# Moving the core's own projection tiles from the convolution turns to the level steps and chunk links of a gated DeltaNet

### What does this kernel compute?

```
h = rms_norm(x, norm_w)
qkv_a, z_a, a_in, b_in, q_b, k_b, v_b, z_b, gate_a, gate_b = split(h @ w_in)
qkv_a = silu(causal_depthwise_conv(qkv_a, conv_w))          # 4 taps
q_a, k_a, v_a = split(qkv_a);  q_a, k_a = l2norm(q_a), l2norm(k_a)
# chunk_gated_delta_rule, per head and chunk:
L     = strict_lower((k * beta) @ k.T * decay)
t_inv = inverse(eye + L)
v_new = t_inv @ (v * beta) - (t_inv @ (k * beta * exp(g))) @ S
o     = (q * exp(g)) @ S + lower(q @ k.T * decay) @ v_new
S     = S * exp(g_last) + (k * exp(g_last - g)).T @ v_new
o_a = rms_norm(o) * silu(z_a);   y_a = o_a @ w_out_a
o_b = rms_norm(diff_attention(q_b, k_b, v_b)) * silu(z_b);   y_b = o_b @ w_out_b
y   = sigmoid(gate_a) * y_a + sigmoid(gate_b) * y_b
x   = x + y @ w_out
```

### Which lines change?

- The own tiles leave the turns. All 28 (4 query, 8 z, 16 gate) are now projected in three products with split weights; each of the two groups of level steps has 5 of them, each of the 16 chunks has one, cut in three parts that stand behind the three links, and 2 follow the last chunk. The float32 gate products and the sum `own_f` are gone.
- The key turns run by pairs of passes: all heads for the first 1024 tokens, then all heads for the others. So each key tile's weights are loaded and split twice (12 weight tiles for the turns where there were 8), and three columns (`halo`) carry the convolution over the seam.
- The preparations run one per turn, from turn 4 to turn 20, and take the keys from on-chip memory (`out_t`), not back from DRAM. The inversion of blocks starts at turn 13 and is nearly over by the turns' end.
- The diagonal blocks are gathered by DMA and no longer by ScalarE.

```
-CHAN_FIRST = (WIDTH, 0)
+CHAN_FIRST = (WIDTH, WIDTH + P)
...
+    order = [(i, 2 * half + g) for half in range(HALVES) for i in STREAMS for g in range(2)] + [(HEADS + i, g) for i in STREAMS for g in range(TG)]
+    for u, (tile, g) in enumerate(order):
+        turn = Turn()
+        turn.at, turn.tile, turn.group, turn.lead, turn.width, turn.mine = u, tile, g, 0, NB, False
+        turn.key = tile < HEADS
+        turn.weight = g // 2 * HEADS + tile if turn.key else HEADS + tile
+        turn.first = g % 2 == 0 if turn.key else g == 0
+        turn.halo = turn.key and g == 2
+        turn.saves = turn.key and g == 1
...
+    LEVEL_TILES = 5
+    CHUNK_TILE = {t: LEVEL_TILES + t if t < EARLY else 2 * LEVEL_TILES + t for t in range(TT)}
+    LATE_TILES = range(2 * LEVEL_TILES + TT, OWN_TILES)
+    first_tile = lambda g: g * (LEVEL_TILES + EARLY)
+    IN_TURN, OUT_TURN = {13: 0, 23: 1}, 22
+    SUBST_TURNS = {14: (0, 3), 15: (0, 3), 16: (0, 4), 17: (0, 4), 18: (0, 4), 19: (0, 4), 20: (0, 4), 21: (0, 4),
+                   24: (1, 3), 25: (1, 3), 26: (1, 3), 27: (1, 3), 28: (1, 3), 29: (1, 3), 30: (1, 3), 31: (1, 3)}
 
...
-        own_f = sb("own_f", [P, KT, OWN])
-        sq = own_f[:, 0:2 * NB // OWN, :].rearrange("p (m c) t -> p m (c t)", m=2)
...
+                for b in range(P // BLK):
+                    sp.dma_start(rows_in[quad(b), span(n, i), :], LT_u[quad(b), j % LT_RING, :, quad(b)]).then_inc(s_gath[j % LT_RING], 16)
...
+            def row_out(x):
+                r = x - QUERIES
+                act.wait_ge(s_mm, KV_TURNS + x + 1)
...
-            def gather(m):
-                n, i = m // HEADS, m % HEADS
-                act.wait_ge(s_lt, m + 1)
...
+            def event(x):
+                if query(x):
+                    start_taps(query(x))
+                if query(x - Q_SILU):
+                    activate(query(x - Q_SILU))
+                if query(x - Q_TURN):
+                    square(query(x - Q_TURN))
+                if x >= QUERIES:
+                    row_out(x)
+                if W_RING <= x + W_RING < OWN_TILES:
+                    split_w(KV_TILES + x + W_RING)
 
             def levels(g):
...
+                        copy(QT[:, i].rearrange("p j c t -> p (j c t)"), bankQ(i)).then_inc(s_qt, 1)
+                event(CHUNK_TILE[t] - 1)
...
+            write_out(kv(KV_TURNS - 3))
+            for p in range(KV_TILES + 1, KV_TILES + W_RING):
+                split_w(p)
+            place(0)
+            write_out(kv(KV_TURNS - 2))
+            event(0)
+            write_out(kv(KV_TURNS - 1))
             nc.vector.memset(S[:, :, :], 0.0).then_inc(s_state, 1)
-            nc.vector.tensor_scalar(neg_eg[:, :, :], k.eg[:, :, :], -1.0, None, ALU.mult).then_inc(s_neg, 1)
-            some_steps(1, AT_ONCE)
+            event(1)
+            some_steps(1, 3)
+            event(2)
+            some_steps(1, STEPS)
+            event(3)
+            blocks_out(1)
+            place(1)
             dve.wait_ge(s_wd, 16)
-            dve.wait_ge(s_neg, 1)
-            dve.wait_ge(s_state, 1)
+            dve.wait_ge(s_state, 2)
             for t in range(EARLY):
                 residual(t)
-                some_steps(1, SHARE)
+                event(CHUNK_TILE[t] - 1)
                 state(t)
-                if t == OUT_CHUNK:
-                    some_steps(1, STEPS)
-                    blocks_out(1)
-                if t == PLACE_CHUNK:
-                    place(1)
+            for x in range(first_tile(1) - 1, first_tile(1) + LEVEL_TILES - 1):
+                event(x)
             for t in range(EARLY, TT):
                 residual(t)
...
-                            keys(m)
+                    last = split3(nc, out, hi[:, c, :], lo[:, c, :], h_hi[g][:, c, :], h_lo[g][:, c, :], c == 0, c == KT - 1)
+                    if c == 2 and 0 <= u - DECAY_LAG < UNITS:
+                        decay(u - DECAY_LAG)
+                    if c == 4 and 0 <= u - KEY_LAG < UNITS:
+                        keys(u - KEY_LAG)
                 last.then_inc(s_mm, 1)
...
-            def gate(g, part):
-                p = len(tiles) + g
-                if part == 0:
-                    pe.wait_ge(s_w[p % RAW], (p // RAW + 1) * 16)
-                    if g < OWN_BANKS:
-                        pe.wait_ge(s_ownf, 1)
-                        pe.wait_ge(s_lt, UNITS)
-                    else:
-                        pe.wait_ge(s_tanh, g - OWN_BANKS + 1)
-                for c in range(part * KT // 2, (part + 1) * KT // 2):
-                    last = nc.tensor.matmul(ps_own[:, g % OWN_BANKS, 0:OWN], gate_raw(g)[:, c, :], own_f[:, c, :], start=c == 0, stop=c == KT - 1)
-                if part:
-                    last.then_inc(s_gmm, 1)
+            def own_tile(x, part=None):
+                p = KV_TILES + x
+                lead = LEAD if x < QUERIES else 0
+                out = ps_own[:, x % OWN_BANKS, 0:OWN + lead]
+                t = slice(NB - OWN - lead, NB)
+                hi, lo = weights(p)
+                for c in range(KT) if part is None else (range(0, 3), range(3, 6), range(6, KT))[part]:
+                    if c == 0:
+                        pe.wait_ge(s_wlo, p + 1)
+                        if x < OWN_BANKS:
+                            pe.wait_ge(s_lt, UNITS)
+                        elif x - OWN_BANKS < QUERIES:
+                            pe.wait_ge(s_conv, (KV_TURNS + x - OWN_BANKS + 1) * HALO)
+                        else:
+                            pe.wait_ge(s_row, x - OWN_BANKS - QUERIES + 1)
+                    last = split3(nc, out, hi[:, c, :], lo[:, c, :], h_hi[TG - 1][:, c, t], h_lo[TG - 1][:, c, t], c == 0, c == KT - 1)
+                if c == KT - 1:
+                    last.then_inc(s_mm, 1)
+                    if query(x - Q_TURN):
+                        transpose(query(x - Q_TURN))
 
             def level5_first(n):
                 j, g, k0 = level_bank(n), group(n), n % PER * PK
@@ -1383,7 +1385,7 @@
...
             def levels(g):
+                x = first_tile(g)
+                own_tile(x)
+                if g == 0:
+                    transpose(kv(KV_TURNS - 2))
                 for step in (level5_first, level5, level6_first, level6):
-                    for n in range(g * PER, (g + 1) * PER):
+                    for n in passes(g):
                         step(n)
-                    half()
+                    x += 1
+                    own_tile(x)
+                    if g == 0 and x == 1:
+                        transpose(kv(KV_TURNS - 1))
 
...
+                own_tile(CHUNK_TILE[t], 0)
...
+                own_tile(CHUNK_TILE[t], 1)
...
+                own_tile(CHUNK_TILE[t], 2)
...
-            for u in range(len(turns)):
-                project(turns[u])
-                if u >= LAG and turns[u - LAG].conv:
-                    transpose(turns[u - LAG])
-                for m in pair_of(turns[u]):
-                    gram(m)
-                if turns[u].value in GATE_TURNS:
-                    for part in range(2):
-                        gate(GATE_TURNS[turns[u].value], part)
-            for turn in turns[-LAG:]:
-                transpose(turn)
+            for u in range(KV_TURNS):
+                project(u)
+                if kv(u - LAG):
+                    transpose(kv(u - LAG))
+                if 0 <= u - KEY_LAG < UNITS:
+                    gram(u - KEY_LAG)
             levels(0)
             for t in range(EARLY):
                 state(t)
-                half()
             pe.wait_ge(s_S, EARLY * HEADS)
             levels(1)
             for t in range(EARLY, TT):
                 state(t)
+            for x in LATE_TILES:
+                own_tile(x)
             for i in STREAMS:
                 pe.wait_ge(s_on, i + 1)
                 for c in range(OT):

```

More of the change, by code:

```diff
@@ L580, in phase_chan_delta @@
     turns = []
[L581 to L612, removed]
@@ L613, in phase_chan_delta @@
-    assert all(sum(n for g, n in SUBST_TURNS.values() if g == x) == want for x, want in ((0, STEPS), (1, STEPS - AT_ONCE - SHARE * (EARLY - 1))))
+    order = [(i, 2 * half + g) for half in range(HALVES) for i in STREAMS for g in range(2)] + [(HEADS + i, g) for i in STREAMS for g in range(TG)]
[7 more added lines that the diff above has]
+        turn.saves = turn.key and g == 1
+        turns.append(turn)
@@ new lines, in phase_chan_delta @@
+    for x in range(QUERIES):
+        turn = Turn()
+        turn.at, turn.tile, turn.group, turn.lead, turn.width, turn.mine = KV_TURNS + x, x, None, LEAD, OWN, True
+        turn.key, turn.weight, turn.halo, turn.saves = False, KV_TILES + x, False, False
+        turns.append(turn)
+    norm_no = lambda turn: turn.at if turn.key else KEY_TURNS + turn.tile
+    normed = lambda turn: turn is not None and (turn.key or turn.mine)
+    tap_tile = lambda turn: turn.tile if turn.mine else turn.tile + HEADS
@@ new lines, in phase_chan_delta @@
```

(104 more changed lines are left out.)

684 lines of the change are left out of this document (305 added, 379 removed).

### What does the profiler show before the change?

One profiled execution on the slowest core, in us unless ns is written; L12 is line 12 of the kernel. 1 busy time (PEld: TensorE's weight loads), 2 busy tenths in 40 slices (PEclk: granted clock), 3 DMA queues, 4 the chain that ended last, 5 costly groups with the idle time before them and its releaser, 6 DMA issues. The chain is left out here.

```text
span 936.5 us, 14047 instructions; the slowest of 8 cores (921.4 to 936.5 us)
## 1 busy us (share of the span) xinstructions
PE 789.8 (84%) x5346; PEld 691.0 (74%) x5346; DVE 493.9 (53%) x1028; ACT 373.2 (40%) x822; POOL 170.1 (18%) x172
## 2 busy tenths in 40 slices
PE   3899999998499999886889998797898048985597
PEld 3899988887388888775778886697797026865596
DVE  3545444335347665524368658267045137897681
ACT  4646432223234433355665112232334135764440
POOL 1000004522101110214120011000001103335320
PEclk9999999999799999998999999699789556999799
DMA  6533332332524452344471664967520789887251
GB/s 189 192 116 121 73 124 68 91 90 78 149 66 118 106 137 74 85 127 127 143 208 61 174 185 139 255 176 192 148 52 1 127 155 208 190 198 253 93 178 46
DMA packets 156582, 124.35 MB, mean 133 GB/s; under 512 B 16225, under 2 KB 132449, under 8 KB 156513
## 3 DMA queue, kind: packets, MB, share of 16 engines
q1 hardware_dynamic: 156514, 123.44, 49.0%
HBM read 87.24 MB, written 36.18 MB: 132 GB/s over the span
## 5 line engine op out<-in xcount | busy, mean ns | idle before, releaser
L58 PE MATMUL ap_ps<-ap_w_hi,h_hi 128*128 128x260 f32 (+1 forms) x400 | 133.7, 334 | 4.0 <-DVE ap_w_lo L407 2.5
L60 PE MATMUL ap_ps<-ap_w_hi,h_lo 128*128 128x260 f32 (+1 forms) x400 | 130.8, 327 | 0.0
L59 PE MATMUL ap_ps<-ap_w_lo,h_hi 128*128 128x260 f32 (+1 forms) x400 | 130.4, 326 | 0.0
L1132 DVE SCALAR_TENSOR_TENSOR cd_acc<-cd_ps,taps,cd_acc 128x512 f32<-128x512 f32 (+2 forms) x96 | 72.0, 750 | 101.0 <-ACT cd_acc L951 98.8
L58 PE MATMUL cd_ps<-h_hi,cd_kv_hi 128*128 128x512 f32 x256 | 105.6, 413 | 8.3 <-DVE cd_kv_lo L1121 8.3
L60 PE MATMUL cd_ps<-h_hi,cd_kv_lo 128*128 128x512 f32 x256 | 101.3, 396 | 0.0
L59 PE MATMUL cd_ps<-h_lo,cd_kv_hi 128*128 128x512 f32 x256 | 100.9, 394 | 0.0
L58 PEld LDWEIGHTS ap_ps<-ap_w_hi,h_hi 128*128 128x128 f32 x400 | 76.8, 192 | 10.7 <-DVE ap_w_lo L407 2.9
L60 PEld LDWEIGHTS ap_ps<-ap_w_hi,h_lo 128*128 128x128 f32 x400 | 76.6, 192 | 6.4
L59 PEld LDWEIGHTS ap_ps<-ap_w_lo,h_hi 128*128 128x128 f32 x400 | 76.8, 192 | 5.9
L1376 PE MATMUL cd_ps_own<-cd_own_f,w_stage 128*128 128x256 f32 x256 | 67.7, 418 | 5.1 <-DMA w_stage<-in_w_in 5.1
(11 more groups left out here) (243 smaller groups left out, 1744.9 us busy)
## 6 DMA issues: line engine op xcount, KB each, us to landing
w_stage<-in_w_in SPq DMA_DIRECT2D x48, 512.0 KB, 5.5
ap_x_ring<-in_x SPq DMA_DIRECT2D x16, 512.0 KB, 4.0
k_s<-ap_x_ring SPq DMA_DIRECT2D x32, 256.0 KB, 2.8
a_s<-cd_out_t SPq DMA_DIRECT2D x32, 256.0 KB, 3.2
at_kk<-k_s SPq DMA_DIRECT2D x32, 256.0 KB, 8.5
v_s<-ap_v_out SPq DMA_DIRECT2D x16, 256.0 KB, 2.2
cd_K_u<-a_s SPq DMA_DIRECT2D x16, 256.0 KB, 3.0
kt_s<-cd_KT_u SPq DMA_DIRECT2D x16, 256.0 KB, 4.1
```

Source lines behind the costliest of these rows:

```text
L58: nc.tensor.matmul(out, w_hi, x_hi, start=first, stop=False)
L59: nc.tensor.matmul(out, w_hi, x_lo, start=False, stop=False)
L60: return nc.tensor.matmul(out, w_lo, x_hi, start=False, stop=last)
L1132: nc.vector.scalar_tensor_tensor(part, bank(turn, back, start), taps[:, tap_tile(turn), TAPS - 1 - back:TAPS - back], part, ALU.mult, ALU. ...
```

### What were the times without the change?

| what | value |
|---|---|
| time, median of 3 runs | 941.87 us (936.91 to 970.16) |
| the profiled execution's own time | 938.26 us |
| its span (slowest core, 3; the cores: 921.4 to 936.5) | 936.5 us |
| PE, DVE, ACT, POOL busy in the span | 84%, 53%, 40%, 18% |

### Did it help?

Change in run time: -4.6%.

The changed kernel took 898.23 us (median of 4; 892.49 to 903.73). Its ratio to the kernel before is 0.954, with a 95% interval of 0.946 to 0.962. In some executions of either kernel the cores of a die show a lower granted clock than the others and the time is longer; the ratios here leave these executions out. The profiled execution's slowest core has a span of 898.2 us; it had 936.5 us before.

The account below looks back on a forecast made before the run. The prediction took TensorE to bound the stage: 78 us less in the turns, about 33 more in the chain and some 3 of weight waits, written as 48 us off, gave 892 us, between 874 and 916.

Parts of the forecast that it names:

- 78 us less in the turns: Turns: without own tiles and gates, with one preparation per turn, they take 243 us against 321, so 78 us less.
- 33 more in the chain: Level steps and chunks: the tiles placed there give back about 33 us of what the turns save.
- 3 of weight waits: Chain: 512 KB weight tiles queue behind loads of keys and values, up to 5 us, some 3 in the net.
- the waits allowed for: Turns: 8 us of waits, since VectorE has nearly a full turn's work where blocks are inverted.
- The other two terms: Turns: 32 turns of 6.09 us are 195 us; sixteen preparations add about 2.5 us each, 40 us.
- 2.85 us per late chunk: Late chunks: TensorE is nearly full at 2.96 us per chunk, so each tile adds 2.85 us, eight add 23.
- 7 us of block copies: Early chunks: some 7 us of block copies leave them, set against 9 us more for whole tiles in eight chunks.
- The step that failed: Level steps: each group swaps two gates for five tiles, plus 8 us, perhaps half of it given back.
- waits and clock give something back: Level steps: waits and the low clock (0.72 and 0.73) give back perhaps half of each group's 8 us.
- Slower, the other side: Turns and chunks: VectorE paces turns at 8 us, late weights hold up every chunk, about 945 us; chance of slower 0.02.

### Why was the prediction right, and where a step of it was off?

The prediction was 892 us (874 to 916); the changed kernel took 898.23 us, 0.954 of the kernel before. The main cause is that 86 us left the turns and 43 us came back behind them. What left is 60 us of TensorE's work for twelve own tiles and eight gates, and about 20 us in which it waited for preparations in pairs. What came back is less than the work of the tiles that now stand there, because much of it fills time in which TensorE waits: 20 of the 24 products of all 28 tiles, 67 us of work, cost 27 us there, against 63 us when they were put into the turns. The way from the first projection to the first level product (the first 32-wide product that joins the blocks' inverses) went from 325.0 to 238.7 us, and from there to the attention's first scores the time grew from 166.1 to 209.4 us.

**The total.** The prediction's terms (78 us less in the turns, 33 more in the chain, 3 of weight waits) add up to 42 us less, and it wrote 48, and 892 is 50 less than 941.87 us; the terms as written would give 900. That the measured 898 lies so near to this is also luck, since several terms missed by 5 us or more, in both directions.

**The turns (predicted 78 us less; the same stretch, up to the first own tile or the end of the last gate, went from 321 to 235, 86 less).** The sum took 34 us for twelve own tiles, 26 us for eight gates and most of 20 us of idle time off. All that and the waits allowed for went: the changed turns show 233 us of TensorE work in 235 us, so the 8 us allowed for waits where VectorE inverts blocks were not needed. The other two terms missed by 5 us each and cancelled: 32 turns at 5.93 us are 190 us, not 195, which leaves 45 us for the sixteen preparations, 2.8 each and not 2.5.

**Neither part gives this alone, which the sum did not say.** It treated the old turns as bound by TensorE, so that each tile gives its time back. With 49 us of the tiles' products left out of the old turns, and 20 us out of the old chain, the way to the first level product shrank by only 20.5 us and the whole kernel took 0.969 of its time. The 20 us in which pairs of preparations waited for log decays and for VectorE's products stayed (19.9 before, 20.6 then), and most of the tiles' time went into other waits: for VectorE in the key turns, for a weight tile, and for the last activation (9.7 us instead of 3.5). With the new preparations but 67 us of tile-like products in the turns, TensorE worked 296.6 of 298 us, and the kernel took 0.992: the way to the first level product was 26 us shorter than before, and the chain 15 us longer. With both together, 0.954. With the new preparations TensorE is the only limit of the turns, and moving the tiles out then pays: the changed kernel beside these runs took 0.952, and 0.992 against that is 38 us for the same number of products.

**The chunks (predicted 2.85 us per late chunk; measured 2.58).** Late chunks that nothing else delayed went from 2.96 to 5.54 us apart, and from the residual of chunk 8 to that of chunk 15 it took 18.0 us more. These are seven steps, for which the prediction's size gives 20; it had put down 23 for eight, and the eighth tile falls into the stretch behind. With 20 of the 24 products of each tile left out, they came every 3.31 us: TensorE is the limit there, and the tile hides almost nothing. Nor does its being cut in three matter much: in one piece it gave 5.81 us between chunks. Early chunks were put at about 5.8 us against 4.7, less 7 us of block copies: 2 us more in all; it was 3.0 over seven steps. The sums agree better than what they are made of: the later early chunks came every 5.54 us, but the first three took 7.66, 6.38 and 6.45 us, and in the first of them the state update stood in VectorE's order behind the norm of the queries, which waited 2.43 us for ScalarE.

**The step that failed is the level steps, put at 4 us more for each group; they took 12.2 and 6.5 us more.** Even with the tiles' products moved into the turns, 4 of 24 left per tile, they took 9.8 and 7.9 us more than before, so it is not the products that made them longer. Two things were wrong in the step. First, VectorE's order: transposes and copies of the second half's inverted blocks (8.2 us) now stand ahead of chunk 0's residual, and TensorE waited 7.26 us for it. The prediction counted these copies as time that leaves the early chunks, and did not ask where they went. The Trainium skill, in "TensorE: Matmul & The Clock Gate", in the specification table, has VectorE take its instructions strictly in order, and the trace agrees: the first keys-times-state products, which started at 532.00 us, ended at about 533 us, and the residual behind them started at 541.73, without an idle moment of VectorE before it. Moved into chunks 2 to 6, the same copies freed 5 us and cost 3 us there, since VectorE's own work fills these links; the kernel gained 1.7 us, which is within its scatter. Second, what a tile's products cost in level steps is not its 2.85 us: 20 of each tile's 24 products, 24 us for ten tiles, brought about 2 us when they were left out, with the tiles' weight loads and splits kept. With them the granted clock in the two groups was 0.86 and 0.88; without, 0.58 and 0.62; before the change 0.72 and 0.73. The products fill idle time, and the clock was higher with them. The Trainium skill, in "TensorE: Matmul & The Clock Gate", section "Part 1: The HAM clock gate", states that the default is the throttled clock and that activity lifts it, between 1.2 and 2.4 GHz; the traces agree in so far as the mean level fell from 0.86 and 0.88 to 0.58 and 0.62 when nothing but products was taken away. So the prediction's idea that waits and clock give something back was right, but they gave back nearly all of the products' cost and not half, and it missed the wait behind VectorE's copies.

**The end of the stage was left out of the sum.** The two tiles behind the last chunk stand ahead of the last transposes in TensorE's order: from the residual of chunk 15 to the first scores it took 35.0 us instead of 31.3, and 28.6 with 20 of the 24 products of each tile left out. By terms, against the 42 us: 8 us better in the turns, 11 worse in the level steps, 1 worse in the early chunks, 5 better in the late ones, 4 worse at the end, 3 better since waits for weights, where there were any, are already in these stretches, and 5 worse in the start and in the unchanged rest; that makes the 38 us of the span.

**Slower, the other side, did not come near.** VectorE's 20 further weight splits did not pace the turns (VectorE was busy 175.6 of 235 us), and the late chunks lost nothing to weights (TensorE 44.00 of 44.00 us busy). Late weights do show in the second group of level steps: ScalarE waited 6.2 us there for a weight tile whose split stands ahead of its copies of the level products. TensorE had tiles to do and waited 0.8 us; with most of the tiles' products left out, ScalarE waited 11.9 and TensorE 10.4 us.

What stays open: how much of the second group of level steps, which takes about 42 us with or without the tiles' products, belongs to the loads. DMA is busy 0.92 to 0.98 of it, against 0.39 before; the late weight tile explains the 10.4 us, but in the changed kernel's trace TensorE also stands still for 5.9 us without a releaser. No run here took the loads away. Of the first group's 12.2 us, the copies ahead of the residual explain about 5 to 7; the rest was not traced to a cause. Nor was it tried which part of the new preparations (one per turn, keys from on-chip memory, the key order by halves) gives what.

### What carries over to other kernels?

Moving work off a stage pays only as far as that stage is bound by the engine that is relieved: leave the work out there in one run, and see what the time does, before counting it. Products put into a chain of dependent links cost nearly all their time where TensorE is already full between the links (2.23 of 2.38 us here), and nearly none where it waits (about 2 of 24 us), so fill such stretches first. Leaving products out does not price what comes with them: the loads and splits of their weights stay in the chain. When pieces of another engine's work are moved ahead of a dependent chain, look for the first instruction of the chain in that engine's program order.

### What did the runs show of the hardware?

The granted clock of a stretch of small dependent products was higher when full-size products stood between them. The level steps with tiles of 24 products had 0.86 and 0.88 of full clock over 49 and 43 us; with 4 products per tile 0.58 and 0.62 over 46 and 42 us. With the same 4 products per tile and the other 20 moved into the turns it was 0.56 and 0.60. Ten times 20 products of 0.119 us, 24 us at full clock, changed the time by only about 2 us: they filled idle time, and the clock was higher; how much each of the two gave was not separated.
